# Last group of the down projection in four passes over columns, its sums of squares on GpSimd, part of the final scaling on ScalarE and GpSimd

### What does this kernel compute?

```python
def rmsnorm(x, g):
    y = x * lax.rsqrt(jnp.mean(x * x, axis=-1, keepdims=True) + EPS)
    return y * g

def sq_relu_mlp(h, w_up, w_down):          # D_MODEL 2048, D_FF 8192
    a = jax.nn.relu(jnp.einsum('btd,df->btf', h, w_up))
    return jnp.einsum('btf,fd->btd', a * a, w_down)

x = x + mixer(rmsnorm(x, norm_mix_g), ...)
x = x + sq_relu_mlp(rmsnorm(x, norm_ffn_g), w_up, w_down)
y = rmsnorm(x, final_norm_g)
```

### What does the change do?

The last group goes in four passes of 320, 272, 256 and 240 columns. GpSimd adds the squares (ring of 4 buffers instead of 3). In the first three passes blocks 12 to 15, and in the last 10 to 15, are scaled by ScalarE (times g) and then GpSimd (times 1/rms); the others by VectorE as before. The scaling of a pass stands among the blocks of the next one; the matmul of ones of a pass stands behind block 1 of the next.

```diff
+PASSES = [(0, 320), (320, 272), (592, 256), (848, 240)]
+BY_POOL = [(12, 13, 14, 15)] * 3 + [(10, 11, 12, 13, 14, 15)]
...
-        DN_LAST = [(d, tb) for tb in range(3) for d in range(16)]
-        SS_AFTER = {(1, 1): 0, (7, 2): 1, (15, 2): 2}
+        DN_LAST = [(d, k) for k in range(4) for d in range(16)]
+        SS_AFTER = {(1, 1): 0, (1, 2): 1, (1, 3): 2, (15, 3): 3}
...
         def gpsimd_program():
...
+            def scale_out(d, k):
+                c0, n = PASSES[k]
+                eng.wait_ge(s_rs, RSI[(2, k)])
+                eng.wait_ge(s_gx, GX_STEP[(d, k)])
+                eng.tensor_tensor(out=X1[d][:, c0:c0 + n], in0=X1[d][:, c0:c0 + n], in1=RSB[:, c0:c0 + n], op=ALU.mult
+                                  ).then_inc(s_yp, 1)
+
+            for d, k in DN_LAST:
+                c0, n = PASSES[k]
+                if d > 0:
+                    i = SQ_STEP[(2, d, k)]
+                    eng.wait_ge(s_sq, i)
+                    eng.wait_ge(s_acc, ACC_STEP[(2, d, k)] - 1)
+                    eng.tensor_tensor(out=ACC[:, c0:c0 + n], in0=ACC[:, c0:c0 + n], in1=RR7[i % 4][:, 0:n], op=ALU.add
+                                      ).then_inc(s_acc, 1)
+                if k > 0 and d >= 6 and d % 2 == 0 and d // 2 - 3 < len(BY_POOL[k - 1]):
+                    scale_out(BY_POOL[k - 1][d // 2 - 3], k - 1)
+            for d in BY_POOL[3]:
+                scale_out(d, 3)
...
         def scalar_program():
...
             for d, tb in DN_LAST:
                 eng.wait_ge(s_read["dve"], RANK[("dn", 7, d, tb)])
                 square(2, d, tb)
+                if d in BY_POOL[tb]:
+                    c0, n = PASSES[tb]
+                    eng.activation(out=X1[d][:, c0:c0 + n], in_=X1[d][:, c0:c0 + n], func=AF.Identity, scale=GV[:, 2, d:d + 1]
+                                   ).then_inc(s_gx, 1)
                 if (d, tb) in SS_AFTER:
                     rsqrt_row(2, SS_AFTER[(d, tb)])
...
         def vector_program():
...
-            for n, (d, tb) in enumerate(DN_LAST):
-                eng.wait_ge(s_read["dve"], RANK[("dn", 6, d, tb)])
-                mix_add(("dn", 7, d, tb), d, tb)
-                if n >= 1:
-                    take_square(2, *DN_LAST[n - 1])
-                if tb == 1 and d >= 4:
-                    scale_out(d - 4, 0)
-                if tb == 2 and d % 4 == 3:
-                    scale_out(12 + d // 4, 0)
-            take_square(2, *DN_LAST[-1])
-            for tb in (1, 2):
-                for d in range(16):
-                    scale_out(d, tb)
+            for d, k in DN_LAST:
+                c0, n = PASSES[k]
+                eng.wait_ge(s_read["dve"], RANK[("dn", 6, d, 2)])
+                b = got(("dn", 7, d, k))
+                eng.tensor_tensor(out=X1[d][:, c0:c0 + n], in0=bank(b, n), in1=X1[d][:, c0:c0 + n], op=ALU.add
+                                  ).then_inc(s_read["dve"], 1)
+                if k > 0 and 4 <= d < 16:
+                    scale_out(d - 4, k - 1)
+            for d in range(16):
+                if d not in BY_POOL[3]:
+                    scale_out(d, 3)
```

More of the change, by code:

```diff
@@ L145, in build @@
         RR0 = [view(o_ws + s * 2048, F32, 512) for s in range(3)]
-        RR7 = [view(o_ws + 10240 + s * 2048, F32, 512) for s in range(3)]
+        RR7 = [view(o_ws + 10240 + s * 2048, F32, 512) for s in range(4)]
         XS0 = view(o_hc, F32, 16 * 512).rearrange("p (c t) -> p c t", c=16)
@@ L267, in build @@
                 LAST += [done((8 * (g - 1) + 2 * (f // 2) + 1, "m4")) for f in range(8)]
-            LAST += [done(("dn", g, 2 * i + 1, 2)) for i in range(8)]
+            LAST += [done(("dn", g, 2 * i + 1, 2 if g < 7 else 3)) for i in range(8)]
+        GX_STEP = {key: n + 1 for n, key in enumerate((d, k) for k in range(4) for d in BY_POOL[k])}
         BLK_WO, BLK_UP = 24, 40
@@ L284, in build @@
         for k in (1, 2):
-            for tb in range(3):
+            for tb in range(2 + k):
                 RSI[(k, tb)] = 3 * k + tb + 1
@@ L308, in build @@
         s_t, s_ws, s_relu = sem("h_sums"), sem("w_sums"), sem("relu_cc")
+        s_yp, s_gx = sem("y_ready_pool"), sem("x_times_g")
         s_y, s_out, s_copy = sem("y_ready"), sem("y_out"), sem("hist_out")
@@ L368, in sync_program @@
             n_out = 2
-            for tb, (c0, n) in enumerate(TBK):
+            n_dve, n_pool = 0, 0
+            for k, (c0, n) in enumerate(PASSES):
                 for d in range(0, 16, 2):
-                    eng.wait_ge(s_y, 16 * tb + d + 2)
+                    if d in BY_POOL[k]:
+                        n_pool += 2
+                        eng.wait_ge(s_yp, n_pool)
+                    else:
+                        n_dve += 2
+                        eng.wait_ge(s_y, n_dve)
                     src = X1Q[d // 4].rearrange("p (d t) -> p d t", d=4)[:, d % 4:d % 4 + 2, c0:c0 + n]
@@ L463, in sum_squares @@
             def sum_squares(k, tb, src, steps):
-                c0, n = (TBK if k else TB)[tb]
+                c0, n = (TB, TBK, PASSES)[k][tb]
                 b = begin(("ss", k, tb))
@@ L631, in down @@
                 def down(d, tb, chunks, first, last):
-                    c0, n = TBK[tb]
+                    c0, n = (TBK if g < 7 else PASSES)[tb]
                     slot = weights(BLK_UP + 16 * g + 8 + d // 2)
@@ L677, in rsqrt_row @@
             def rsqrt_row(k, tb):
-                c0, n = (TBK if k else TB)[tb]
-                i = RSI[(k, tb)]
+                c0, n = (TB, TBK, PASSES)[k][tb]
                 b = got(("ss", k, tb))
@@ L788, in square @@
             def square(k, d, tb):
-                c0, n = TBK[tb]
+                c0, n = (TBK if k == 1 else PASSES)[tb]
                 i = SQ_STEP[(k, d, tb)]
+                slots, first = (3, 37) if k == 1 else (4, 83)
                 if d == 0:
@@ L793, in square @@
                 else:
-                    dst = (RR if k == 1 else RR7)[i % 3][:, 0:n]
-                    if SQ_STEP[(k, d, tb)] > 36:
-                        eng.wait_ge(s_acc, ACC_BEFORE[i - 3])
+                    dst = (RR if k == 1 else RR7)[i % slots][:, 0:n]
+                    if i >= first:
+                        eng.wait_ge(s_acc, ACC_BEFORE[i - slots])
                 eng.activation(out=dst, in_=X1[d][:, c0:c0 + n], func=AF.Square).then_inc(s_sq, 1)
@@ L1032, in take_square @@
                     i = SQ_STEP[(k, d, tb)]
-                    add_square(ACC[:, c0:c0 + n], (RR if k == 1 else RR7)[i % 3][:, 0:n], i)
+                    add_square(ACC[:, c0:c0 + n], RR[i % 3][:, 0:n], i)
             for n, (d, tb) in enumerate(WO_ORDER):
@@ L1129, in vector_program, with scale_out @@
                             weight_sums(4 * g, d - 13)
[L1131 to L1134, removed]
+            def scale_out(d, k):
+                c0, n = PASSES[k]
+                eng.wait_ge(s_rs, RSI[(2, k)])
+                eng.wait_ge(s_read["dve"], RANK[("dn", 7, d, k)])
                 eng.scalar_tensor_tensor(out=X1[d][:, c0:c0 + n], in0=X1[d][:, c0:c0 + n], scalar=GV[:, 2, d:d + 1],
                                          in1=RSB[:, c0:c0 + n], op0=ALU.mult, op1=ALU.mult).then_inc(s_y, 1)
-            for n, (d, tb) in enumerate(DN_LAST):
-                eng.wait_ge(s_read["dve"], RANK[("dn", 6, d, tb)])
-                mix_add(("dn", 7, d, tb), d, tb)
-                if n >= 1:
-                    take_square(2, *DN_LAST[n - 1])
-                if tb == 1 and d >= 4:
-                    scale_out(d - 4, 0)
-                if tb == 2 and d % 4 == 3:
-                    scale_out(12 + d // 4, 0)
-            take_square(2, *DN_LAST[-1])
-            for tb in (1, 2):
-                for d in range(16):
-                    scale_out(d, tb)
+            for d, k in DN_LAST:
+                c0, n = PASSES[k]
+                eng.wait_ge(s_read["dve"], RANK[("dn", 6, d, 2)])
[7 more added lines that the diff above has]
+                    scale_out(d, 3)
         sync_program()
```

### What does the profiler show before the change?

How to read it: one execution, slowest core, us unless ns; L and a number is a source line. 1 busy time by engine, 2 the same in 40 slices (tenths; PEclk the granted TensorE clock), 3 DMA queues, 4 the chain that set the end, 5 groups by cost and what they waited for, 6 DMA issues and landing times.

```text
span 1341.6 us, 26031 instructions; the slowest of 8 cores (1334.5 to 1341.6 us)
## 1 busy us (share of the span) xinstructions
PE 1266.5 (94%) x9394; PEld 746.4 (56%) x9394; DVE 704.6 (53%) x1178; ACT 391.6 (29%) x650; POOL 120.4 (9%) x211
## 2 busy tenths in 40 slices
PE   4687999999999999999999999999999999999992
PEld 1333445544444445864774685586477468558541
DVE  3454484564344576544644554553464455455588
ACT  4522747465333100320230140032023013004432
POOL 1220302100000000000000000000000000000000
PEclk9798999999999999999999999999999999999996
DMA  8868576669416543444444434444344443444415
GB/s 188 210 123 170 116 150 124 126 165 255 87 20 116 96 78 66 78 81 77 73 86 70 82 70 79 77 72 88 65 85 74 79 79 67 78 78 82 77 63 205
DMA packets 43403, 136.13 MB, mean 101 GB/s; under 512 B 8288, under 2 KB 10464, under 8 KB 42720
## 3 DMA queue, kind: packets, MB, share of 16 engines
q0 software_dynamic: 25488, 89.73, 39.5%
q1 hardware_dynamic: 17792, 44.73, 11.1%
HBM read 201.37 MB, written 12.11 MB: 159 GB/s over the span
## 4 chain that ended last, share of the span: by engine, by line
PE 88%; DMA 4%; DVE 3%; issue 2%; SPq 1%; ACT 1%; DVEq 0%; POOL 0%; ACTq 0%; POOLq 0%
PE psum L637 33%; PE psum L586 27%; PE psum L563 9%; PE psum L460 8%; PE psum L623 4%; PE psum L518 3%; DMA arena<-xs 2%; PE psum L499 1%; DMA arena<-arena 1%; DMA arena<-w_in 1%; DVE arena L944 1%; SPq L341 1%; PE psum L542 1%; DVE arena L1135 1%; DVE arena L1026 1%
## 5 line engine op out<-in xcount | busy, mean ns | idle before, releaser
L637 PE MATMUL psum<-arena 128*128 128x512 bf16 (+1 forms) x3072 | 474.3, 317 | 2.0 <-DVE arena L1026 1.4
L637 PEld LDWEIGHTS psum<-arena 128*128 128x128 bf16 x3072 | 231.7, 98 | 245.4 <-issue 3.8
L586 PE MATMUL psum<-arena 128*128 128x272 bf16 x3136 | 365.5, 279 | 0.8
L1026 DVE TENSOR_TENSOR arena<-psum,arena 128x512 f32<-128x512 f32 (+1 forms) x432 | 218.0, 532 | 281.4 <-PE psum L637 228.5
L586 PEld LDWEIGHTS psum<-arena 128*128 128x128 bf16 x3136 | 305.9, 98 | 58.6 <-issue 2.7
L460 PE MATMUL psum<-arena 128*128 128x512 bf16 (+1 forms) x1056 | 167.6, 321 | 5.6 <-DVE arena L876 3.1
L821 ACT ACTIVATE arena<-psum 128x272 f32<-128x272 f32 x56 | 22.2, 397 | 416.6 <-PE psum L586 400.7
L460 PEld LDWEIGHTS psum<-arena 128*128 128x128 bf16 x1056 | 84.5, 100 | 88.3 <-issue 10.3
L563 PE MATMUL psum<-arena 128*128 128x512 bf16 (+1 forms) x768 | 118.1, 317 | 0.0
L830 ACT ACTIVATE arena<-psum 128x544 f32<-128x544 f32 x56 | 34.9, 623 | 201.5 <-DVE arena L1111 201.5
L563 PEld LDWEIGHTS psum<-arena 128*128 128x128 bf16 x768 | 57.6, 98 | 60.4
(11 more groups left out here) (75 smaller groups left out, 746.5 us busy)
## 6 DMA issues: line engine op xcount, KB each, us to landing
arena<-w_up POOLq DMA_DIRECT2D x64, 512.0 KB, 5.1
arena<-w_down POOLq DMA_DIRECT2D x64, 512.0 KB, 5.2
arena<-arena SPq DMA_DIRECT2D x128, 100.0 KB, 5.0
arena<-w_in POOLq DMA_DIRECT2D x24, 512.0 KB, 9.9
arena<-xr SPq DMA_DIRECT2D x4, 2176.0 KB, 12.0
arena<-xs SPq DMA_DIRECT2D x16, 512.0 KB, 13.4
arena<-w_out POOLq DMA_DIRECT2D x16, 512.0 KB, 7.0
y<-arena SPq DMA_DIRECT2D x16, 512.0 KB, 3.2
```

Of the source, the lines that this page charges most:

```text
L586: ins = eng.matmul(bank(b, SUB), lhs[:, c, :], rhs[:, c, :], start=(first and c == 0), stop=(c == 7), skip_group_check=not first)
L637: ins = eng.matmul(bank(b, n), lhs, ATP[f // 2][:, f % 2, c0:c0 + n], start=(f == 0), stop=(f == 7))
L1026: eng.tensor_tensor(out=X1[d][:, c0:c0 + n], in0=bank(b, n), in1=X1[d][:, c0:c0 + n], op=ALU.add).then_inc(s_read["dve"], 1)
```

### How long did it take before?

| | us |
|---|---|
| median of 3 runs (1343.09 to 1343.47) | 1343.26 |
| profiled execution | 1342.78 |
| its span, slowest core | 1341.6 |
| TensorE busy | 1266.5 (94%) |
| VectorE busy | 704.6 (53%) |
| ScalarE busy | 391.6 (29%) |
| GpSimd busy | 120.4 (9%) |

### What was expected?

GpSimd was taken as the limit: pass 0 ends at about 1272, passes 1 to 3 at 1325.7, the stores at 1338.8; 1.2 more gave 1340, less 2 or 3 for overlap: 1337.5 us, range 1327 to 1347.

### Faster or slower?

The kernel now needs 0.75% more time.

| | us |
|---|---|
| kernel before | 1343.86 |
| changed kernel | 1354.08 |
| ratio (95% interval) | 1.0075 (1.0064 to 1.0086) |
| profiled execution of the changed kernel | 1352.68 |
| its span, slowest core | 1351.6 (cores: 1344.6 to 1351.6) |

Both are medians. The forecast was 1337.5 us and faster. One experiment, the last, ran on a chip on which the kernel before itself took 1357.98 us, because groups of cores had a lower granted clock there; of it only the ratio is used, and the trace of a core at the full clock.

The account below looks back on a forecast made before the run.

Parts of the forecast that it names:

- VectorE is the limit before, and is freed: Last down group: a 512-column block costs VectorE 1.86 us, TensorE 1.75; after the change about 0.75 against 0.87 at 256 columns.
- GpSimd becomes the limit: Last down group after the change: GpSimd, adding squares and multiplying, sets the pace; passes 1 to 3 cost it 13.7, 12.9, 12.3 us.
- Its adds cost 0.80, 0.70, 0.67 and 0.64 us, and pass 0 ends at 1272: GpSimd's square adds of 320, 272, 256 and 240 columns, sized from 352 ns (94 columns) and 1174 ns (512).
- VectorE's scaling blocks GpSimd, 14.8 us in three passes: VectorE's scaling holds GpSimd up 12 times a pass: 5.4, 4.8 and 4.6 us in passes 1 to 3.
- GpSimd's work and its blocking, added up, are the length of a pass: Passes 1 to 3: GpSimd's 13.7, 12.9, 12.3 us plus blocking of 5.4, 4.8, 4.6 us, from about 1272 to 1325.7.
- Some overlap of the two engines takes 2 or 3 us off: VectorE and GpSimd overlapping, its size not derived, should take 2 or 3 us off the 1340 us.
- From the last sum to the end 13.1 us (1.8, 7.5 and 3.8): Behind the last pass: sum, Ln and Exp 1.8 us, last scaling in turns 7.5, stores 3.8, from 1325.7 to 1338.8.
- The slower case, 1349 us, by a hand-over gap of 0.12 us and full blocking: A gap of 0.12 us before each of GpSimd's 80 operations, with full blocking, gives 1349 us; slower had chance 0.22.
- Without any blocking about 1325: If VectorE's scaling did not hold GpSimd up at all, the kernel would take about 1325 us.

Follow-up runs that it names:

- One experiment, the last: Changed kernel with 1/rms read from PSUM and the matmul of ones behind block 4; ratio to the kernel before on the same chip 0.9927 (0.9905 to 0.9948).

### Why was the prediction wrong?

The prediction held that the change frees VectorE, that GpSimd then sets the pace of the passes, and that this still ends earlier: 1337.5 us. It took 1354.08, 0.75% more than before.

The main cause of the loss: GpSimd finishes the sum of each pass late, and TensorE's matmul of ones for that sum, two blocks into the next pass, stands in order and waits for it (with the one at the end 17.8 us in four waits, 7.3 in the kernel before). While TensorE stands, no new squares are made; so GpSimd, just done, stands 2.3 to 3.5 us itself, and TensorE restarts at a granted clock of 0.54 to 0.66. This refilling costs 12.1 us in three passes: with the matmul of ones moved from behind block 1 to behind block 4 and nothing else changed, the three passes took 51.2 us instead of 63.3, GpSimd's idle time before its adds in them fell from 18.1 to 6.0 us, and the kernel took 1343.71 us (ratio 0.9994).

Beside it stands a second cost of about 10 us: VectorE's scaling and GpSimd hold each other up. With the scaling's factor 1/rms read from PSUM instead of SBUF the kernel took 1343.39 us. With both removed it was faster than the kernel before, at a ratio of 0.9927 (0.9905 to 0.9948). So neither GpSimd's adds nor the four passes doom the change by themselves. With the adds back on VectorE the loss was gone too (1.0001), since then GpSimd is no link of the sum; but there was no gain, as VectorE had three operations a block again (1.16 us a block of 272 columns, against TensorE's 0.93).

Step by step:

- *VectorE is the limit before, and is freed.* Right. Its residual adds wait 33.4 us for TensorE over the group (12.8 before), and the scaling behind the last sum fell from 13.8 to 6.6 us.
- *GpSimd becomes the limit.* Right. All four sums are waited for on GpSimd's last add.
- *Its adds cost 0.80, 0.70, 0.67 and 0.64 us, and pass 0 ends at 1272.* Too low. Without VectorE's interference 320, 272 and 240 columns took 0.863, 0.761 and 0.693 us, and each add waits for the one before it. The chain of waits gives the step in pass 0 (L466 is GpSimd's add; start, duration):

```profile
1270.27 0.86 POOL arena L466
1271.27 0.87 POOL arena L466
```

  1.00 us from start to start, 0.14 of it hand-over; 15 adds make pass 0 end at 1275.3, 3.3 us late. In passes 1 to 3 the prediction had 38.9 us for GpSimd's own work; the kernel without either of the two costs (1/rms from PSUM, matmul of ones behind block 4) needed 46.3. The Trainium skill, GPSIMD Engine Reference, section 3.1, puts an add of two inputs on GpSimd at about 2.6 cycles an element; at the 1.2 GHz of its section 1 that makes an estimate of 2.2 ns a column, and the trace agrees: (863 - 693)/80 = 2.1 ns.
- *VectorE's scaling blocks GpSimd, 14.8 us in three passes.* The mechanism was right, the size too big: 8.1 us, 63.3 against 55.2 with 1/rms in PSUM. Of these only 3.8 are GpSimd's operations getting shorter (45.9 to 42.1 us); the rest is GpSimd waiting less for squares. Where the refilling is gone, with the matmul of ones behind block 4, 1/rms in PSUM takes 4.9 us off the passes (51.2 to 46.3). The two engines share the delay: VectorE's scaling of 320 columns grew from 542 to 777 ns, GpSimd's multiplication from 866 to 1047. That PSUM is not simply the faster source shows in a kernel that leaves GpSimd without work in this group: from SBUF the scaling took 547 ns there. The Trainium skill, SBUF — State Buffer, section "Who interferes with whom", says that a VectorE instruction with two inputs in SBUF contends with a GpSimd instruction that reads SBUF; the trace agrees, as 777 against 542 ns shows.
- *GpSimd's work and its blocking, added up, are the length of a pass.* This is the step that failed: it takes the next square to be there always. GpSimd's operations in passes 1 to 3 took 45.9 us with the blocking in them, less than the 53.7 forecast for both; but GpSimd was idle for 18.1 us before its adds. The refilling behind each sum, 12.1 us, was in no term.
- *Some overlap of the two engines takes 2 or 3 us off.* Not shown. Each cost measured by itself, 46.3, 8.1 and 12.1 add up to 66.5 us for passes that took 63.3. But these 3.2 us are no overlap of engines: the 8.1 holds some of the refilling, GpSimd's shorter waits for squares. That the size is the same is luck.
- *From the last sum to the end 13.1 us (1.8, 7.5 and 3.8).* Right in total, with luck: from 1338.5 to 1351.6 is 13.1, but in parts of 2.4, 6.6 and 4.2, whose misses cancel.
- *The slower case, 1349 us, by a hand-over gap of 0.12 us and full blocking.* The gap was real, at 0.14 us between dependent adds (there are 78 operations, 60 adds and 18 multiplications, not 80). The blocking was not full, and the refilling stood in its place.
- *Without any blocking about 1325.* Far too low: with 1/rms in PSUM it took 1343.39 us, with the longer adds and most of the refilling still there.

Sum: 1272 + 53.7 + 13.1 = 1338.8 was forecast for the span; 1275.3 + 63.3 + 13.1 = 1351.7 is what the trace shows, 1351.6 but for rounding. Inside the 63.3 stand 46.3 for GpSimd without the two costs (7.4 above the forecast), 4.9 for the blocking (9.9 below it) and 12.1 for the refilling. The first two misses nearly cancel; the third is the loss.

Not settled: how the 12.1 us of refilling divide between the lower clock and the empty chain of ScalarE and GpSimd; no run separates the two. An estimate for the first two sums: TensorE's 44 instructions right behind them took 9.8 us, and at the pace of the full clock that followed (114 instructions in 13.0 us, 99 in 10.5; the two pairs of matmuls of ones 0.78 and 0.70) they would take about 6. How much of these 4 us reached GpSimd is open.

### What carries over to other kernels?

When a reduction moves to a slower engine, look for the in-order consumer that waits for it: place that wait so late that the producers keep the slower engine fed meanwhile, or the slower engine, already the limit, stands idle behind each sum while the chain refills (here 18.1 us of idle time, and 6.0 with the wait three blocks later). Count an engine's work as its start-to-start time in a dependent chain, not its busy time. And if GpSimd must run beside VectorE, give VectorE's instructions one operand in PSUM where they can have it.

### What did the runs show of the hardware?

- VectorE's scaling with two inputs in SBUF and GpSimd's operations hold each other up, with the delay on both sides (542 to 777 ns, 866 to 1047 ns at 320 columns). With one input in PSUM VectorE's took 542 ns in the same place, and with two in SBUF but GpSimd without work 547.
- The granted clock behind a wait is not told by the wait's length alone: after 2.84 us it was 0.55 over the next 3.7 us in the changed kernel, after 2.96 us it was 1.00 over the next 4.7 us with the matmul of ones behind block 4.
- Dependent adds of 320 columns on GpSimd follow each other with 0.14 us between them, at 0.87 us each.
